# Where twelve conditioning units stand in the weight stream of a two-layer trunk

### What does this kernel compute?

```python
c_act = jax.nn.silu(c)
for l in range(DEPTH):
    ada = (c_act @ w_ada[l] + b_ada[l])[:, None, :]
    sh_m, sc_m, gt_m, sh_f, sc_f, gt_f = jnp.split(ada, 6, axis=-1)
    h = rmsnorm(x, g_mix[l]) * (1.0 + sc_m) + sh_m
    z = h @ w_in[l] + b_in[l]
    ...                       # gMLP, pooling and conv branches, sigmoid gates -> merged
    x = x + gt_m * (merged @ w_out[l])
    h = rmsnorm(x, g_ffn[l]) * (1.0 + sc_f) + sh_f
    gu = h @ w_ffn_in[l]
    g_part, u_part = jnp.split(gu, 2, axis=-1)
    x = x + gt_f * ((jax.nn.silu(g_part) * u_part) @ w_ffn_out[l])
return rmsnorm(x, g_final)
```

### What does the change do?

The units of `GT_F` (both layers) move to just ahead of `FG0`, and those of layer 1's `GT_M` to just ahead of layer 1's `G0`. For these two blocks TensorE takes the units before it waits for the norm, not at the start of the block's product. The other vectors' units are spread anew: in layer 0, 12 units over the eight blocks that held 16; in layer 1, eight units over every second one of sixteen blocks that held 16. Layer 0's first two vectors, and layer 1's first two, stay.

```diff
-for _l, _vectors, _blocks, _each in (
-        (0, [(0, v) for v in (GT_M, SH_F, SC_F, GT_F)], BLOCKS[1:9], 2),
-        (0, [(1, SH_M), (1, SC_M)], BLOCKS[9:17], 1),
-        (1, [(1, GT_M), (1, SH_F)], BLOCKS[3:11], 1), (1, [(1, SC_F), (1, GT_F)], BLOCKS[11:19], 1)):
+for _l, _vectors, _blocks in (
+        (0, [(0, v) for v in (GT_M, SH_F, SC_F)], BLOCKS[1:9]), (0, [(1, SH_M), (1, SC_M)], BLOCKS[9:17]),
+        (0, [(0, GT_F)], ["FG0"]), (1, [(1, GT_M)], ["G0"]),
+        (1, [(1, SH_F), (1, SC_F)], BLOCKS[3:19:2]), (1, [(1, GT_F)], ["FG0"])):
     _units = [(*v, q) for v in _vectors for q in range(VEC_UNITS)]
     for _k, _b in enumerate(_blocks):
-        ADA_BEFORE[_l, _b] = _units[_k * _each:(_k + 1) * _each]
+        ADA_BEFORE[_l, _b] = _units[_k * len(_units) // len(_blocks):(_k + 1) * len(_units) // len(_blocks)]
...
+ADA_IN_GAP = ("G0", "FG0")
...
-                for al, vec, q in ADA_BEFORE.get((l, b), []):
-                    if (al, vec) not in ADA_FIRST:
-                        ada_unit(al, vec, q)
+                if b not in ADA_IN_GAP:
+                    ada_units(l, b)
...
+            def ada_units(l, b):
+                for al, vec, q in ADA_BEFORE.get((l, b), []):
+                    ada_unit(al, vec, q)
...
             for l in range(DEPTH):
+                if l:
+                    ada_units(l, "G0")
                 for t in TILES[l]:
...
                     gemm(l, f"OUT{j}", {W: mg}, {W: halves(l, "m")}, between={} if j else {1: lambda: m_turn(1)})
+                ada_units(l, "FG0")
                 for j in range(2):
                     pe.wait_ge(*xn_ready.at(l, "n2", W, j))
```

### What did one profiled run look like?

How to read it: one execution, slowest core, us unless ns; L and a number is a source line. 1 busy time by engine, 2 the same in 40 slices (tenths; PEclk the granted TensorE clock), 3 DMA queues, 4 the chain that set the end, 5 groups by cost and what they waited for, 6 DMA issues and landing times.

```text
span 756.6 us, 7876 instructions; the slowest of 8 cores (745.8 to 756.6 us)
## 1 busy us (share of the span) xinstructions
PE 628.0 (83%) x2696; PEld 433.5 (57%) x2696; DVE 602.4 (80%) x1085; ACT 414.6 (55%) x516; POOL 11.3 (1%) x9
## 2 busy tenths in 40 slices
PE   2569998998999588689999499896996899698884
PEld 0157675665777467478877376553553555465562
DVE  4163579999999869799778699997888577888875
ACT  1034435555634577478667374644545295486661
POOL 0002000000000000000000030000000000000000
PEclk9859998999979799989999989998888899799987
DMA  8999999999989788849999999999999899699990
GB/s 246 342 328 335 331 329 333 322 288 322 333 292 304 282 269 276 304 156 300 311 333 333 330 333 323 338 334 334 333 340 335 292 328 330 207 312 341 332 320 16
DMA packets 32248, 229.81 MB, mean 304 GB/s; under 512 B 3600, under 2 KB 3728, under 8 KB 4688
## 3 DMA queue, kind: packets, MB, share of 16 engines
q1 hardware_dynamic: 32208, 229.30, 92.1%
HBM read 229.03 MB, written 0.26 MB: 303 GB/s over the span
## 4 chain that ended last, share of the span: by engine, by line
PE 42%; DVE 26%; DMA 20%; ACT 5%; issue 5%; SPq 1%; DVEq 0%; ACTq 0%
DMA raw<-weights_in 20%; DVE wlo L798 12%; PE psum L1208 8%; PE psum L1209 8%; PE psum L1210 8%; DVE conv L920 6%; PE psum L1200 4%; PE psum L1204 3%; PE psum L1205 3%; PE psum L1262 3%; ACT whi L539 2%; PE psum L1193 2%; PE psum L1372 1%; PE psum L1303 1%; DVE tmp_b L873 1%
## 5 line engine op out<-in xcount | busy, mean ns | idle before, releaser
L798 DVE TENSOR_TENSOR wlo<-raw,whi 128x1024 fp32r<-128x1024 f32 x290 | 347.5, 1232 | 56.8 <-ACT whi L539 55.5
L539 ACT CAST whi<-raw 128x1024 fp32r<-128x1024 f32 x290 | 291.4, 1049 | 175.4 <-DMA raw<-weights_in 142.2
L1208 PE MATMUL psum<-whi,h 128*128 128x512 f32 x280 | 115.2, 411 | 16.5 <-DVE wlo L798 14.4
L920 DVE SCALAR_TENSOR_TENSOR conv<-zc,col,conv 128x128 f32<-128x128 f32 (+1 forms) x480 | 117.9, 314 | 0.1
L1209 PE MATMUL psum<-whi,h 128*128 128x512 f32 x280 | 113.1, 404 | 0.0
L1210 PE MATMUL psum<-wlo,h 128*128 128x512 f32 x280 | 112.7, 402 | 0.0
L1262 PE MATMUL psum<-raw,cact 128*32 128x512 f32 x384 | 61.2, 731 | 24.0 <-DMA raw<-weights_in 24.0
L1208 PEld LDWEIGHTS psum<-whi,h 128*128 128x128 f32 x280 | 55.2, 197 | 32.0 <-issue 13.7
L1210 PEld LDWEIGHTS psum<-wlo,h 128*128 128x128 f32 x280 | 54.9, 196 | 12.2
L1209 PEld LDWEIGHTS psum<-whi,h 128*128 128x128 f32 x280 | 55.3, 197 | 11.5
L1204 PE MATMUL psum<-whi,h 128*128 128x512 f32 x70 | 32.6, 465 | 4.8 <-DVE wlo L798 3.4
(11 more groups left out here) (224 smaller groups left out, 896.8 us busy)
## 6 DMA issues: line engine op xcount, KB each, us to landing
raw<-weights_in SPq DMA_DIRECT2D x212, 1024.0 KB, 16.1
ln_gb<-ln_rows_in SPq DMA_DIRECT2D x2, 1024.0 KB, 22.2
ws_t<-ws_in SPq DMA_DIRECT2D x1, 1024.0 KB, 34.1
fix<-fixed_in SPq DMA_DIRECT2D x1, 704.0 KB, 28.5
x_w<-x_in SPq DMA_DIRECT2D x1, 512.0 KB, 11.4
x_e<-x_in SPq DMA_DIRECT2D x1, 512.0 KB, 13.0
ws_t<-ws_in SPq DMA_DIRECT2D x1, 512.0 KB, 15.3
g_final<-final_in SPq DMA_DIRECT2D x1, 512.0 KB, 13.6
```

The source lines that it names most:

```text
L539: nc.scalar.copy(hi_slot(s), raw_slot(s)).then_inc(*hi_done.up(s))
L798: V.tensor_tensor(lo_slot(s), raw_slot(s), hi_slot(s).bitcast(f32), ALU.subtract).then_inc(*lo_done.up(s))
L920: i = V.scalar_tensor_tensor(out=a, in0=zs, scalar=w, in1=a, op0=ALU.mult, op1=ALU.add)
L1208: pe.matmul(to, hi, w_hi, start=start, stop=False)
```

### How long did it take before?

| | before |
|---|---|
| median of 3 runs | 766.83 us (758.67 to 771.16) |
| profiled execution, its time | 758.42 us |
| its span, slowest core | 756.6 us |
| TensorE (PE) busy | 628.0 us, 83% |
| VectorE (DVE) busy | 602.4 us, 80% |
| ScalarE (ACT) busy | 414.6 us, 55% |
| weight and data queue | 229.30 MB, 92.1% of 16 engines' span |
| the adaLN products (L1262), 48 units | 61.2 us busy on PE |
| chain that ended last | PE 42%, DVE 26%, DMA 20%, ACT 5%, issue 5% |

### What happened to the run time?

New time over old: 1.0202, so slower.

The changed kernel takes 772.53 us (median of 12 runs, 767.85 to 778.45), the kernel before 763.39 us (12 runs, 755.24 to 772.0). The ratio is 1.0202, with a 95% interval of 1.0167 to 1.0236: it is slower; whether by more than 2% the interval leaves open. In part of the executions of every kernel here, pairs of neighbouring cores have a lower granted clock and end later; the slower executions of before are left out of the ratio, whereas ten of the twelve of the change have such a pair, so the ratio holds a few us of this too. Cores are therefore compared as well: the 52 cores of the change's runs with a mean granted clock of at least 0.90 have a median span of 764.3 us, the eight of the profiled execution before 752.9 us.

What follows compares the result with a forecast made beforehand. Bounds by turns: the weight stream and the norm, transposes and modulation TensorE waits for. 15.5 us of holes plus 2 us of clock, less about 4 us, gives 13.5 us won: 753 us, between 741 and 764 us.

Steps and rivals of the forecast that it cites:

- what can be won is stream time that now lies idle: Ahead of both layers' feed-forward blocks: filling the idle weight stream wins 15.5 us.
- The holes: Idle weight stream ahead of the feed-forward: 8.05 us in layer 0 and 7.45 us in layer 1.
- some idle time reappears in layer 0's convolution: In layer 0's convolution, which VectorE paces, some idle time returns; part of a deduction of about 4 us.
- consumes nothing: Ahead of the feed-forward blocks TensorE consumes nothing with the ring full; units consumed there free four places, 12.8 us of transfers.
- A transfer of 22.4 us in the chain of waits: At the end of layer 0's feed-forward, the chain of waits ends on the nearly saturated stream for 22.4 us.
- Its first weights come up to 12.8 us later, mostly hidden under the stream's own limit: Ahead of layer 1's first block: no hole, nothing won; first weights up to 12.8 us later, mostly hidden.
- Less about 4 us: they convert the next block's first weights before they do the norm: In the gaps, VectorE and ScalarE convert late weights before the norm; with layer 0's convolution idle time, about 4 us lost.
- The other side, the norm waiting in all three gaps at some 6 us each, 771 us,: Strongest opposing case: the norm in all three gaps waits some 6 us for late weights, eating the gain; 771 us.
- The clock, 2 us.: Ahead of both feed-forward blocks the granted clock of 0.50 to 0.84 should rise, worth about 1 us each.

### Why was the prediction wrong?

The forecast was 753 us, from 15.5 us of idle stream to be won. The kernel became slower: by 2.0% in the timed runs, by 11.4 us on cores with a full clock (764.3 us against 752.9).

**The main cause** is that the moves lengthened layer 1's mixer, and that filling the gaps shortened nothing behind them: the stretch from layer 0's gap to its last residual takes 108 us before and 110 after, that from layer 1's gap to the end 109 and 110. With layer 1's GT_M, SH_F and SC_F put back into the mixer and only the two GT_F vectors left in the gaps, the loss fell from 11.4 to 3.3 us. Two parts stand out in those 8.1 us. The respread put the last SC_F unit ahead of PB0, the first block of the pooling branch's own weights, so that its sum and VectorE's reading of it stood between PB0 and the mean of the convolution's norm, which uses the same result bank. With that unit one place earlier the loss was 7.4 us, 4.0 us less, and the kernel before with layer 1's last two vectors turned round, so that such a sum stands there, ended 5.6 us later. The four GT_M units ahead of layer 1's first block delay the weights behind them: alone they cost 4.1 us, and putting them back together with the rest of the respread took off another 4.1 us.

**The step that failed: "what can be won is stream time that now lies idle".** The holes were read rightly (8.05 and 7.45 us) and were filled: the stream's share ahead of layer 0's feed-forward went from 0.00 to 1.00. But an idle stream is worth time only where somebody waits for it. Behind layer 0's gap TensorE was busy for all but 3.7 of 90 us before the change (core 0), and the mixers that lost units hardly got shorter: in layer 0's convolution VectorE is busy for nearly all of the time (49.53 of 50 us with layer 0's GT_F alone moved), and layer 1's mixer, with layer 1's GT_F alone taken out of it, won about 3 us for four units of 3.2 us each and gave them back ahead of the feed-forward. So the idle time only moved: 12.0 us from 100 to 150 us and 17.9 us in layer 1's mixer. With layer 0's GT_F alone moved to the gap, the hole was filled, 15 us of rest opened at 150 to 200 us, and the time was 2.0 us longer. The forecast had named this place, "some idle time reappears in layer 0's convolution", but within a term of 4 us. It also took TensorE for idle in the holes ("consumes nothing"); the rows show it busy for 4.18 and 5.00 of 5 us in their second slices. A transfer of 22.4 us in the chain of waits was taken for a limit; that figure is how long the transfer took, not how long an engine stood still for it.

The Trainium skill, on the page "Perfetto Trace Analysis" under "Optimization Strategy", says that a kernel whose most-contended engine changes over time may gain from interleaving its regimes. This case shows the condition: the regime that gives work away has to become shorter by it, and here it did not.

**"Its first weights come up to 12.8 us later, mostly hidden under the stream's own limit".** This second step held in its "mostly", but the sum has no term for the rest: with layer 1's GT_M alone at that place 4.1 us of the 12.8 stayed. The stream was the limit there (share 1.00), and a weight that lands later is a block that runs later: in one execution of the change the four cores that reached layer 1 after its weights had landed needed 158 us to the second `w_pb` block, the others 164.

**"Less about 4 us: they convert the next block's first weights before they do the norm".** The waits came, in two of the three gaps: the root between the layers 9.0 us later, the residual ahead of layer 1's feed-forward behind a wait of 4.55 us. But the order was not the price. With the root taken first, layer 1's first product came 6.9 us earlier and the loss was still 11.0 us: some 150 us further on only 1.7 us of the lead was left. With the residuals first it was 12.3 us; the first feed-forward product then waited 4.29 us for a conversion that now stood behind the norm. In layer 0's gap, where the ring was full, there was no such wait.

**The other side, the norm waiting in all three gaps at some 6 us each, 771 us,** came near the measured 772.53 us by luck: it was counted from 766.83 us, where before took 763.39 in the longer series, it has one gap too many, and two runs refuted its cause.

**What the forecast did not price at all** is the respread, taken as free. It holds the SC_F sum, one of the two largest parts.

**The clock, 2 us.** In the gap of layer 0 it rose from 0.50 to 0.82 in the first 5 us and was 0.50 again, the lower of its two levels, in the next; TensorE finished the four units and then stood idle as before. Nothing was won.

What stays open: the two GT_F parts cost about 2 us each alone and 3.3 us together with layer 0's thinner spread; no run takes that apart further, and differences of 2 us are near what such cores scatter by. Nor does a run part the GT_M units from the rest of layer 1's respread with the sum already moved.

### What carries over to other kernels?

Before you fill a hole of a shared stream, ask who waits for the stream behind the hole, and whether the stretch that gives work away gets shorter by it; where an engine paces both, the hole just moves. With the same bytes to move, the stream's idle time shrinks only by as much as the kernel gets shorter: a hole shows a wait somewhere else and is no reserve. When work is spread anew, look at what each piece releases as well as at what it costs: a sum of 0.95 us in the wrong place cost 4 us, as a shared bank and another engine's order held TensorE for 2.43 us, and its clock fell to 0.50 behind the pause. If a wait vanishes and the time stays, the wait was only where the lateness showed.

### What was not expected of the hardware?

Cores of one die had different clocks in the same stretch. The change, core 3, by stretches; it ends at 771.6 us:

```profile
305.00:320.00 15.00, 13.60 (x63) 9.13 (x66) 11.56 (x13) 8.71 (x10) 0.00 (x0) 0.85 0.63 206
...
350.00:375.00 25.00, 25.00 (x99) 20.84 (x99) 20.98 (x20) 18.05 (x20) 0.00 (x0) 0.81 0.98 309
```

Core 0, on the same die, has 1.00 from 350 to 375 us and gets 115 products done there, not 99. Cores 2, 3, 6 and 7 were at 0.81, between the two levels, through layer 0's feed-forward, the other four at 1.00, and this lengthened that feed-forward from about 110 to 120 us; by the end half of it was made up (768.0 to 771.6 us against 761.7 to 764.8 us). In the stretch in which core 3's clock fell, 0.85 on the mean, TensorE was busy for 13.60 of 15 us. Whether the change helps to bring this on is open. The kernel before has pairs with a lower mean clock too: on one chip 20 of 25 executions have a core under 0.89, against 5 of 10 with layer 0's GT_F alone moved. On another chip it is 1 of 7, against 10 of 11 of two versions of the change. And in the ten traces a clock of 0.81 to 0.83 through layer 0's feed-forward stands in five of the six kernels with GT_F ahead of that block, and in none of the four without it.

The Trainium skill, on the page "TensorE: Matmul & The Clock Gate", in "Seeing it yourself", tells of a peak-current limiter that takes the whole die to 13/16 of the clock. The level agrees (0.81); that it takes the whole die does not, as two cores of each die stayed at 1.00 here.
